# Rotation tables of the key and query stage: two loaded tables replaced by products of four small ones

## The edit

The two tables are no longer loaded. The host puts four small tables behind the parameters: the cosine and the (signed) sine at every eighth position of the core's rotated order, 64 bases, and the cosine and sine of the steps 0 to 7, for all 128 partitions, so that each parameter row grows from 40 to 184 float32. GpSimd makes the full tables by cos(b+s) = cos b cos s - sin b sin s and sin(b+s) = sin b cos s + cos b sin s: four products of 128x512 with broadcast operands, two of them into the buffers `k_sin` that the rotation uses later, then one subtraction and one addition. It does so right behind the inverse root of the token rows. The two copies on ScalarE and the two loads go away, and `yT` moves into a region that is used earlier by the memory keys, which frees room for the wider parameters.

```diff
@@ -42,6 +42,8 @@
 HALF = D // 2
 POOL_WINDOWS = (2, 4, 8, 16)
 HALO = max(POOL_WINDOWS) // 2
+STEP = HALO
+BASES = S // STEP
 NEAR = TOK + 2 * HALO
 OWN = slice(0, TOK)
 HIDDEN = 4 * D
@@ -115,7 +117,7 @@
     return n + 1 - sum(b <= n for b in KEY_BLOCKS)
 
 
-def encoder_kernel(nc, x_rot, mem, stream, params, cos_d, sin_d, band_d,
+def encoder_kernel(nc, x_rot, mem, stream, params, band_d,
                    grp_d, gain_rows_d, sel_d, out):
     ctx = ExitStack()
     with ctx:
@@ -233,7 +235,7 @@
         placed, again = region(4)
         mkT = tiles(placed("mkT", HEADS * M), M)
         again()
-        attT = placed("attT", 256)
+        attT, yT = placed("attT", 256), placed("yT", 4 * TOK)
 
         placed, again = region(4)
         junk = placed("square_junk", D)
@@ -241,14 +243,18 @@
         decay = placed("decay", TT * HEADS * TOK)
         hN = tiles(sb("h_near", KD * NEAR), NEAR)
         qT, mqT = sb("qT", HEADS * TOK), sb("mqT", HEADS * TOK)
-        band, yT, grp = sb("band", 4 * TOK), sb("yT", 4 * TOK), sb("grp", 4 * P)
+        band, grp = sb("band", 4 * TOK), sb("grp", 4 * P)
         sig = {b: sb(f"sig_{b}", S) for b in ("r", "p", "m")}
         ident, pair = sb("ident", P), sb("pair", P)
         xh = sb("xh", S)
-        par = sb("params", 3 * KD + 4 + 2 * HEADS + TT)
+        par = sb("params", 3 * KD + 4 + 2 * HEADS + TT + 2 * (BASES + STEP))
         g1, g_mem, g2 = (par[:, KD * j:KD * (j + 1)] for j in range(3))
         pscale, logit = par[:, 3 * KD:3 * KD + 4], par[:, 3 * KD + 4:3 * KD + 4 + 2 * HEADS]
-        places = par[:, 3 * KD + 4 + 2 * HEADS:]
+        places = par[:, 3 * KD + 4 + 2 * HEADS:3 * KD + 4 + 2 * HEADS + TT]
+
+        angles = par[:, 3 * KD + 4 + 2 * HEADS + TT:]
+        base_cos, base_sin = angles[:, 0:BASES], angles[:, BASES:2 * BASES]
+        step_cos, step_sin = angles[:, 2 * BASES:2 * BASES + STEP], angles[:, 2 * BASES + STEP:]
 
         tiny = sb
         ssq, msq, rms = tiny("ssq", 8), tiny("msq", 8), tiny("rms", 8)
@@ -266,7 +272,7 @@
 
         raw_in = [sem(f"raw_in{s}") for s in range(SLOTS)]
         rows_in = [sem(f"rows_in{s}") for s in range(TT + MT)]
-        params_in, rope_in = sem("params_in"), sem("rope_in")
+        params_in, products_set = sem("params_in"), sem("products_set")
         steps_set, ident_set, pair_set, xh_set = sem("steps_set"), sem("ident_set"), sem("pair_set"), sem("xh_set")
         distance_set = sem("distance_set")
         late_in, stored = sem("late_in"), [sem("stored0"), sem("stored1")]
@@ -354,8 +360,6 @@
             for t in range(TT):
                 sp.dma_start(x_nat[:, t, :], x_rot[t * P:(t + 1) * P, :]).then_inc(rows_in[t], 16)
             load_blocks("k")
-            sp.dma_start(cos[0:P // 2, :], cos_d).then_inc(rope_in, 16)
-            sp.dma_start(sin[P // 2:P, :], sin_d).then_inc(rope_in, 16)
             load_blocks("qm")
             for t in range(MT):
                 sp.dma_start(mem_nat[:, t, :], mem[t * P:(t + 1) * P, :]).then_inc(rows_in[TT + t], 16)
@@ -756,8 +760,6 @@
                 square_rows(q - CHUNKS + 1, x_nat[:, q - CHUNKS + 1, :])
 
             half = P // 2
-            act.activation(cos[half:P, :], cos[0:half, :], ACT.Copy)._wait_ge(rope_in, 32).then_inc(rope_set, 1)
-            act.activation(sin[0:half, :], sin[half:P, :], ACT.Copy, scale=-1.0).then_inc(rope_set, 1)
             for q in range(6, KD):
                 round_chunk(q, g1)
             act.activation(decay[:, :], decay[:, :], ACT.Exp)._wait_ge(log_decay_set, 1).then_inc(decay_set, 1)
@@ -1162,6 +1164,23 @@
             def inv_sqrt(dst, src, width):
                 return pool.tensor_tensor(dst, src, minus_half[:, 0:width], ALU.pow)
 
+            def turn_tables():
+
+
+                def times(dst, base, step):
+                    return pool.tensor_tensor(dst[:, :].rearrange("p (b s) -> p b s", s=STEP),
+                                              base.unsqueeze(2).broadcast_to([P, BASES, STEP]),
+                                              step.unsqueeze(1).broadcast_to([P, BASES, STEP]), ALU.mult)
+
+                pool.wait_ge(params_in, 16)
+                times(cos, base_cos, step_cos).then_inc(products_set, 1)
+                times(k_sin[0], base_sin, step_sin).then_inc(products_set, 1)
+                times(sin, base_sin, step_cos).then_inc(products_set, 1)
+                times(k_sin[1], base_cos, step_sin).then_inc(products_set, 1)
+                pool.wait_ge(products_set, 4)
+                pool.tensor_tensor(cos[:, :], cos[:, :], k_sin[0][:, :], ALU.subtract).then_inc(rope_set, 1)
+                pool.tensor_tensor(sin[:, :], sin[:, :], k_sin[1][:, :], ALU.add).then_inc(rope_set, 1)
+
             pool.wait_ge(rms_clear, 1)
             for n, s in enumerate((0, TT, TT + 1)):
                 pool.wait_ge(msq_set, n + 1)
@@ -1171,6 +1190,7 @@
                     for half in range(2):
                         pool.tensor_copy(own_rms[half * TOK:(half + 1) * TOK, :], rms[OWN, 0:2]).then_inc(own_set, 1)
                         pool.wait_ge(own_set, half + 1)
+                    turn_tables()
 
             pool.wait_ge(rope_set, 2)
             for i in range(HEADS):
@@ -1200,9 +1220,10 @@
     f32 = np.float32
     pos = rotated_rows(core)
     own = core * TOK + np.arange(TOK)
-    inv = (f32(10000.0) ** (-np.arange(0, P, 2, dtype=f32) / f32(P))).astype(f32)
-    angle = (pos.astype(f32)[None, :] * inv[:, None]).astype(f32)
-    cos, sin = np.cos(angle).astype(f32), np.sin(angle).astype(f32)
+    inv = (f32(10000.0) ** (-np.arange(0, P, 2, dtype=f32) / f32(P))).astype(f32).astype(np.float64)
+    sign = np.repeat([-1.0, 1.0], P // 2)[:, None]
+    base, step = (np.concatenate([inv, inv])[:, None] * p for p in (pos[::STEP], np.arange(STEP)))
+    angles = [np.cos(base), sign * np.sin(base), np.cos(step), sign * np.sin(step)]
 
     band = np.zeros((NEAR, len(POOL_WINDOWS), TOK), f32)
     for g, w in enumerate(POOL_WINDOWS):
@@ -1213,8 +1234,7 @@
             band[n, g, n] -= f32(1.0)
     part = np.arange(P)
     return {
-        "cos_table": cos,
-        "sin_table": sin,
+        "angles": np.concatenate(angles, axis=1).astype(f32),
         "band": band.reshape(NEAR, -1),
         "select": (part[None, :] // TOK == np.arange(2)[:, None]).astype(f32),
     }
...
```

More of the change, by code:

```diff
@@ L1276 @@
         places = (rotated_rows(core) - core * TOK).reshape(TT, P).T - np.arange(P)[:, None]
+        tables = shape_tables(core)
+        angles = tables.pop("angles")
         in_maps.append({
             "x_rot": np.ascontiguousarray(x[0][rotated_rows(core)]),
-            "params": np.ascontiguousarray(np.concatenate([params, places.astype(params.dtype)], axis=1)),
-            **shared, **shape_tables(core)})
+            "params": np.ascontiguousarray(np.concatenate([params, places.astype(params.dtype), angles], axis=1)),
+            **shared, **tables})
     nc = bass.Bass("TRN2", target_bir_lowering=False)
@@ L1286 @@
     encoder_kernel(nc, ap["x_rot"], ap["mem"], ap["stream"], ap["params"],
-                   ap["cos_table"], ap["sin_table"], ap["band"], ap["grp"],
+                   ap["band"], ap["grp"],
                    ap["gain_rows"], ap["select"], out)
```

## What the kernel has to compute

```python
def rotary(x, pos):
    d = x.shape[-1]
    inv = ROPE_BASE ** (-jnp.arange(0, d, 2, dtype=jnp.float32) / d)
    ang = pos.astype(jnp.float32)[:, None] * inv[None, :]
    cos = jnp.cos(ang)[None, :, None, :].astype(x.dtype)
    sin = jnp.sin(ang)[None, :, None, :].astype(x.dtype)
    x1, x2 = jnp.split(x, 2, axis=-1)
    return jnp.concatenate([x1 * cos - x2 * sin, x1 * sin + x2 * cos], axis=-1)

# in retention_branch; S = 512, 4 heads of 128
    q = rotary(q.reshape(B, S, RET_HEADS, RET_QK_DIM), pos)
    k = rotary(k.reshape(B, S, RET_HEADS, RET_QK_DIM), pos) * (RET_QK_DIM ** -0.5)
```

## Baseline

| what | before |
|---|---|
| time, median of 3 runs | 260.72 us (260.6 to 261.23) |
| profiled execution, its own time | 260.87 us |
| span of that execution (slowest core; all cores 257.0 to 259.1) | 259.1 us |
| bytes moved, mean rate | 83.92 MB, 324 GB/s |
| busy: PE, DVE, ACT, POOL | 82%, 28%, 23%, 5% |

### One profiled run, no edit

One profiled execution on the slowest core, in us unless ns is written; L12 is line 12 of the kernel. 1 busy time (PEld: TensorE's weight loads), 2 busy tenths in 40 slices (PEclk: granted clock), 3 DMA queues, 4 the chain that ended last, 5 costly groups with the idle time before them and its releaser, 6 DMA issues.

```text
span 259.1 us, 3146 instructions; the slowest of 8 cores (257.0 to 259.1 us)
## 1 busy us (share of the span) xinstructions
PE 213.4 (82%) x1178; PEld 114.3 (44%) x1178; DVE 72.9 (28%) x145; ACT 58.5 (23%) x99; POOL 13.3 (5%) x24
## 2 busy tenths in 40 slices
PE   0849999999899999999999988765866765566884
PEld 0838875353896333996954232211221221111252
DVE  0476688964537100330720212010101010000101
ACT  2564726932635160010000011000000003000001
POOL 2211005300000000000100000100000000000000
PEclk9967999999999999999999999999999999998998
DMA  4999999999999999999999999999999999999971
GB/s 135 313 291 364 332 332 357 343 340 350 338 352 310 321 344 339 344 339 342 339 350 335 355 335 334 344 315 335 345 347 333 363 319 328 348 354 339 338 268 47
DMA packets 13237, 83.92 MB, mean 324 GB/s; under 512 B 1620, under 2 KB 1958, under 8 KB 3752
## 3 DMA queue, kind: packets, MB, share of 16 engines
q1 hardware_dynamic: 12936, 83.59, 95.5%
q10 hardware_dynamic: 288, 0.15, 0.2%
HBM read 83.47 MB, written 0.26 MB: 323 GB/s over the span
## 4 chain that ended last, share of the span: by engine, by line
PE 36%; SPq 32%; DMA 25%; DVE 3%; issue 2%; ACT 1%; DVEq 0%; ACTq 0%
SPq L352 31%; DMA ring<-in_stream 25%; PE bank L407 8%; PE bank L432 6%; PE bank L435 6%; PE bank L436 6%; PE bank L468 3%; PE bank L527 3%; PE bank L691 2%; PE bank L515 1%; DVE wk_lo L888 1%; ACT wk_hi L740 1%; SPq L355 1%; DVE decay L945 1%; DVE far L943 1%
## 5 line engine op out<-in xcount | busy, mean ns | idle before, releaser
L407 PE MATMUL bank<-ring,h2T 128*64 128x512 f32 x128 | 30.8, 604 | 14.0 <-DMA ring<-in_stream 13.5
L407 PE MATMUL bank<-ring,h_near 128*64 128x512 f32 x160 | 34.9, 593 | 0.0
L407 PE MATMUL bank<-ring,hidT 128*64 128x512 f32 x96 | 24.7, 641 | 12.2 <-DMA ring<-in_stream 12.2
L407 PEld LDWEIGHTS bank<-ring,h2T 128*64 128x64 f32 x128 | 8.0, 136 | 33.2 <-DMA ring<-in_stream 23.0
L407 PEld LDWEIGHTS bank<-ring,h_near 128*64 128x64 f32 x160 | 11.3, 137 | 21.8 <-issue 21.6
L407 PEld LDWEIGHTS bank<-ring,hidT 128*64 128x64 f32 x96 | 6.3, 145 | 29.9 <-DMA ring<-in_stream 21.8
L432 PE MATMUL bank<-hr_hi,wk_hi 128*128 128x512 f32 x32 | 13.7, 428 | 4.0 <-DVE wk_lo L888 4.0
L1115 DVE TENSOR_SCALAR relu<-bank,rms 128x512 f32<-128x512 f32 x4 | 3.0, 750 | 41.1 <-PE bank L407 41.1
L888 DVE SCALAR_TENSOR_TENSOR wk_lo<-ring,params,wk_hi 128x512 fp32r<-128x512 f32 x16 | 11.5, 748 | 10.9 <-ACT wk_hi L740 10.6
L740 ACT ACTIVATE wk_hi<-ring,params 128x512 fp32r<-128x512 f32 x16 | 11.1, 719 | 14.7 <-PE bank L436 8.8
L435 PE MATMUL bank<-hr_lo,wk_hi 128*128 128x512 f32 x32 | 13.4, 419 | 0.0
(11 more groups left out here) (183 smaller groups left out, 307.2 us busy)
## 6 DMA issues: line engine op xcount, KB each, us to landing
ring<-in_stream SPq DMA_DIRECT2D x74, 1024.0 KB, 28.8
x_nat<-in_x_rot SPq DMA_DIRECT2D x4, 512.0 KB, 7.7
mem_nat<-in_mem SPq DMA_DIRECT2D x2, 512.0 KB, 26.1
ring<-in_stream SPq DMA_DIRECT2D x2, 512.0 KB, 31.0
ring<-in_stream SPq DMA_DIRECT2D x4, 256.0 KB, 24.0
grp<-in_grp SPq DMA_DIRECT2D x1, 256.0 KB, 24.3
cos<-in_cos_table SPq DMA_DIRECT2D x1, 128.0 KB, 14.2
sin<-in_sin_table SPq DMA_DIRECT2D x1, 128.0 KB, 14.9
```

Of the source, the lines that this page charges most:

```text
L407: last = pe.matmul(dst[half * TOK:(half + 1) * TOK, :], lhs(k), w[:, c:c + HALF], start=k == 0, stop=k == 2 * count - 1)
```

## Expected

The prediction took the kernel to be bound by its transfers, where the change acts and at the end. From 260.7 us it took 0.6 us for the shorter stream, giving 260.1 us, with a range of 259.2 to 261.2.

## On the chip

About level: a run takes 0.31% less time than it did.

The changed kernel took 260.25 us (median of 18 runs, 259.69 to 261.04), the kernel before 261.14 us in the same series (18 runs, 260.36 to 261.73). The ratio is 0.9969, with a 95% interval of 0.9960 to 0.9978. By the ratio that is 0.81 us less (0.57 to 1.04 us); the two medians differ by 0.89 us. Some executions show a lower granted clock on one die and a longer time; the ratios and the medians beside them leave these slow ones out, which for the kernel with the products made three times over leaves a single execution.

What follows compares the result with a forecast made beforehand.

Steps and rivals of the forecast that it cites:

- The step that the stream sets the time: Weight loads at the end: the stream becomes 188 KB shorter, 0.58 us at the mean of 324 GB/s.
- The step that GpSimd's work fits in its idle time: GpSimd ahead of the memory rows' mean square: six 128x512 operations take about 9 us, within 17.95 us idle.
- The step that VectorE is slowed and TensorE with it: VectorE beside GpSimd (1.75 us against 0.76 alone): key chunks 1 to 3 us later, TensorE late by about as much.
- The step that the queue of loads swallows the delay: Weight loads, first 60 us: blocks land 20.2 us (median) after issue, a queue deep enough to swallow the engines' delay.
- The way to a slower result that the prediction named: Key chunks and ring slot release held back until loads run dry; 3 us reach the end, 263.1 us; slower 0.14.
- The direction: Whole kernel's time against before: faster 0.36, within 0.3% 0.50, slower 0.14.
- within 0.3%: Whole kernel: a change of less than 0.3% (0.78 us), given a chance of 0.50.

## Looking back

### Why the prediction was right, and where its steps were off

The main cause of the 0.81 us (0.57 to 1.04) is the transfers, which are busy nearly all the time and whose last weight blocks set the end: the change takes 0.19 MB off them. One extra load of 1.05 MB in the changed kernel cost 3.4 us (2.5 to 4.4), so 0.19 MB are worth 0.6 us. With the two 128 KB loads put back, while GpSimd went on making the tables, the kernel took 0.2% more than the one before (ratio 1.0022), and with the same two in the middle of the queue 0.3% more (1.0029), where the changed kernel takes 0.31% less. The engines' side of the change cannot be the gain: it was there in both runs, and the gain was gone.

**The step that the stream sets the time held; its term was somewhat low.** The prediction took 188 KB off the transfers at their mean rate of 324 GB/s, 0.58 us, and named no other gain. Measured were 0.81 us, and 0.58 us lies at the lower end of the interval. The prediction priced all bytes alike. In the traces a 2 KB packet of the table loads, which go into 64 partitions, took about 130 ns on its DMA engine, a 2 KB packet of a load into 128 partitions through the same queue about 100 ns. So the 128 packets of the two tables took 1.0 us of the 16 engines' time; the wider parameters take 0.2 us more than before (46 ns a row instead of 21), which leaves a gain of 0.8 us. What stays open: putting the two loads back cost 1.4 us (0.7 to 2.0) and, in the middle of the queue, 1.6 us (1.1 to 2.0), where the packets give 1.0 us; the cause of the rest, if it is more than noise, was not found. The Trainium skill (SBUF — State Buffer, section "Door 1: The DMA port swizzle") states that a load into 64 partitions has half the ports of one into 128. The traces agree in direction, with packets a third longer and not twice as long; no run separates the ports from other causes.

**The step that GpSimd's work fits in its idle time held.** Six operations were put at 9 us from products of 1.48 us each. The four with broadcast operands took 1.07 us each and the last two 1.32 and 1.29 us, 6.9 us together (20.96 to 27.84 us), well ahead of GpSimd's next operation, the inverse root for the memory rows at 41.37 us.

**The step that VectorE is slowed and TensorE with it held in size, but the mechanism is sharper than a slowdown.** The prediction expected the key chunks 1 to 3 us late. TensorE waited 2.81 us for the fourth chunk, and the keys' rotation on GpSimd began 2.85 us later than before. VectorE's operations were not stretched by a factor: in its chain of small 128x8 operations for the logarithm of the decay, each one beside GpSimd's four products but the reciprocal, 0.17 us alone, ended only when GpSimd's current product ended. They took 0.62 to 0.98 us, and VectorE's part of the fourth key chunk, which follows the chain, came 4.4 us later than in the kernel without the making of the tables (30.13 against 25.70 us). The Trainium skill (SBUF — State Buffer, section "Who interferes with whom") states that GpSimd and VectorE share one pair of ports as an exclusive lock held for a whole instruction, and that a VectorE instruction with one SBUF input outside its two-port modes is free of it. The trace agrees: the ends coincide within 0.03 us, and the one-input reciprocal ran in 0.20 us beside a product. The one-input scalar operations of the chain were held as well; by that rule they ran in a two-port mode, which no row here shows.

**The step that the queue of loads swallows the delay held for this delay, and its margin was smaller than the prediction's number.** It argued from 20.2 us, the median of the first 60 us. What counts is the thinnest place: from 40 to 50 us a block landed 16.1 us after its issue before the change and 11.5 us after it. With the tables not made at all the keys came 4.4 us earlier and the kernel took 259.88 us, by the ratios 0.3 us less with an uncertainty of 0.5 us, so at most 0.8 us of the delay reached the end. With the products made three times over TensorE waited 8.64 us and then ran at a lower clock, the time to landing fell to 7.3 us, the transfers were then busy only 0.51 of the stretch from 50 to 60 us, and the execution took 265.71 us. The way to a slower result that the prediction named, loads that run dry, is thus real; for this queue it begins between a wait of 2.81 and one of 8.64 us.

**The direction** was forecast as a small gain, with "within 0.3%" as the likeliest class; the measured 0.31% (0.22 to 0.40%) lies on that bound. That the time itself, 260.25 us, came within 0.15 us of the forecast 260.1 is in part luck: the kernel before took 261.14 us in the same series, 0.4 us above the 260.7 that the sum started from, and the gain was 0.2 to 0.3 us larger than the 0.58 us, so that two errors partly cancelled.

### What to carry to other kernels

Where the page shows the transfers busy in every slice and the chain ends in them, price a change first by the bytes that it takes off the queue (here 3.3 us for each MB, and by the packets a third more for loads into 64 partitions), and an engine's delay by how thin the queue of loads gets: read the time from issue to landing in the stretch right behind the delay, not its median over a longer one. Work moved to GpSimd is not free because GpSimd is idle: look at what VectorE does in the same stretch, and count its small dependent operations, since each can end up as long as the GpSimd operation beside it. In this kernel the loads hid the 2.8 us that it cost TensorE, all but 0.8 us at most.

### What the runs showed of the hardware

- A chain of 128x8 VectorE operations beside 128x512 GpSimd products goes on at one operation for each product: they began 1.04 us apart (23.18, 24.22, 25.26 us) where they are 0.28 us apart without it (21.48, 21.75, 22.03 us in the kernel before), nearly four times slower. A one-input reciprocal in the chain took its 0.20 us beside a product.
- GpSimd's products with two broadcast operands (64 and 8 elements in a row, spread to 512) took 1.07 us, less than the 1.28 to 1.32 us of its 128x512 operations on two whole inputs.
- A 2 KB packet of a load into 64 partitions took about 130 ns on its DMA engine, of a load into 128 partitions through the same queue about 100 ns.
- TensorE's granted clock outlived a wait of 2.81 us at the upper level, 2.4 GHz (products of 0.39 to 0.40 us behind it). After one of 8.64 us it was 0.59 in the mean of the stretch from 30 to 40 us, with the first products behind it 0.43 us apart instead of 0.23 us, the lower level of 1.2 GHz. In the kernel with the extra load of 1 MB the wait was 5.38 us, and the stretch from 30 to 40 us had 0.66.
